# Splitting the mixer's output projection into high and low parts, with its weights loaded in chunks

## The chip, the cores and the metric

The kernel runs on one core of one Trainium2 chip. The metric is the time of one execution in microseconds (us) on the device; the lower the better. The engines of the core run side by side and wait for each other through semaphores: TensorE (PE, with its weight loads shown as PEld), VectorE (DVE), ScalarE (ACT), GpSimd (POOL) and SyncE (SP), which here only issues transfers.

## What is computed

One layer of a hybrid diffusion backbone over 128 context and 1024 latent tokens (1152 rows of 1024 features, nine tiles of 128 rows). A mixer of two kinds of heads produces 1024 features per token; they pass one output projection and a gated residual. Then comes a norm, the router of a mixture of 64 experts (top 8 per token), the experts, and a last norm. The part of the reference that matters here:

```
mix = jnp.concatenate([y_ml, y_rg], axis=-1).astype(x.dtype) @ lp['w_out']
x = x + g1 * mix

hn2 = rmsnorm(x, lp['norm2']) * (1 + sc2) + sh2
y = moe(hn2.reshape(B * T, D_MODEL), lp['router_w'], ...)
x = x + g2 * y
```

All of it is float32. `w_out` is 1024 x 1024.

## The kernel before

The program is a row of stages, each a block that all engines enter and leave together: the first norm, the RG-LRU heads, the mLSTM heads, `stage_route` (projection, residual, second norm, router, and the table that lists each expert's tokens), `stage_experts`, and `stage_final`. The change is in `stage_route` alone. Its tiles of 128 tokens are numbered t = 0 to 8; the mixer's output lies in on-chip memory as `m.yT`, features on partitions.

Each engine of the stage runs its own list in the order in which it is written, and these lists meet at semaphores:

- SP issues one load of the whole of `w_out` (`wo`, 4 MB), then x of tile 0, six rows of modulation spread over the partitions (gate, shift, scale), the norm's weights `n2row`, the router's weights and bias. The latter nine loads count on one semaphore (`s_in`). Then for each tile it loads x of the next and stores the new x (semaphore `x2_new`) and the normed tile `hn` (`hn_new`).
- TensorE runs `mix(t)`, the projection of tile t: 16 float32 matmuls of 128x128 by 128x512 (two halves of the columns, eight slices of the features), into a pair of banks that alternates with t. Each float32 matmul appears in the trace as two records. In pass t TensorE does `mix(t + 1)`, then eight transposes of `hn` of tile t, the eight router matmuls, and `places(t - 1)`, two small matmuls that count tokens per expert. `mix(0)` and the wait for `s_in` stand ahead of the loop.
- ScalarE in pass t does the sum of squares of the new x of tile t (`sq`, line 1282), copies the two banks of transposes, does the exponential of the router's scores (`ex`, line 1290) and copies the counts (`rank`, line 1276).
- VectorE in pass t does `residual(t + 1)` (lines 1321 to 1329: gate times projection, add x, wait for the sum of squares, a reciprocal root by Newton steps on 128x1 numbers, two passes over 128x1024 for the norm), then `pick(t)` (the choice of experts, from line 1339) and `slots(t - 1)` (the places in the list, to line 1385). `residual(0)` stands ahead of the loop.
- GpSimd clears the experts' accumulator in DRAM once two projections are done, and from then on scatters the list's entries, eight indirect transfers per tile.

So `residual(t + 1)` waits for `mix(t + 1)`, and the transposes of tile t wait for `residual(t)`.

The experts already use the form that the change brings to the projection: a float32 matrix is rounded to `float32r` by a ScalarE copy ("high"), VectorE subtracts that from the original ("low", line 1715), and TensorE adds three products, high x high, high x low and low x high (line 1614).

Of the kernel before, what the change touches and what calls it, by code (L numbers as in the profile page):

```python
# [10 lines left out]
F32 = mybir.dt.float32  # L11
# [3 lines left out]
ALU = mybir.AluOpType  # L15
# [1095 lines left out]
def stage_route(nc, a, m):  # L1111
# [4 lines left out]
    with ExitStack() as ctx:  # L1116
        sb = lambda name, shape, dt=F32: ctx.enter_context(nc.sbuf_tensor(name, shape, dt))
        sem = lambda name: ctx.enter_context(nc.semaphore(name))
        wo = sb("wo", [P, KT, D])
        gate, scale, shift = ([sb(f"{n}2_{s}", [P, D]) for s in range(2)] for n in ("gate", "scale", "shift"))  # L1120
        n2row = sb("n2row", [P, D])
        x = [sb(f"x2_{j}", [P, D]) for j in range(2)]
        hn = [sb(f"hn2_{j}", [P, D]) for j in range(2)]
        sq = sb("sq4", [P, D])
        hT = [sb(f"hT4_{j}", [P, KT, P]) for j in range(2)]
        rw, rbias = sb("rw", [P, KT, NE]), sb("rbias", [P, NE])
        ss, rs, rt = sb("ss4", [P, NT]), sb("rs4", [P, 1]), sb("rt4", [P, 1])
# [15 lines left out]
        before = [sb(f"before{j}", [P, NE], BF16) for j in range(2)]  # L1143
        trib, onesb = sb("trib", [P, P], BF16), sb("onesb", [P, P], BF16)
        nb, incl, cnt = sb("nb", [P, NE]), sb("incl", [P, NE]), sb("cnt", [P, NE])
        blk, first, zero = sb("blk", [P, 4]), sb("first", [P, 1]), sb("zero", [P, D])
        s_entry, s_slots = [sem(f"st_entry{j}") for j in range(2)], sem("ld_slots")
        slotted = sem("slotted")
        wsum = sb("wsum", [P, 1])
        full, free = sem("full4"), sem("free4")  # L1150
        dch = sem("dve_chain4")
        s_wo, s_in, s_x = sem("ld_wo"), sem("ld_route"), [sem(f"ld_x2_{j}") for j in range(2)]
        s_x2, s_hn = [sem(f"st_x2_{j}") for j in range(2)], [sem(f"st_hn2_{j}") for j in range(2)]
        s_zero, zero_set = sem("st_zero"), sem("zero_set")
        mixed, x2_new, x2_sq, hn_new, picked, cnt_in = (sem(n) for n in (
# [3 lines left out]
        @block.sync  # L1159
        def _(sp):  # L1160
            def load_x(t):
                if t >= 2:
                    sp.wait_ge(hn_new, t - 1)
                    sp.wait_ge(s_x2[t % 2], 16 * (t // 2))
                sp.dma_start(x[t % 2][:, :], m.x1[t * P:(t + 1) * P, :]).then_inc(s_x[t % 2], 16)

            def store(t):
                rows = slice(t * P, (t + 1) * P)
                sp.wait_ge(x2_new, t + 1)
                sp.dma_start(m.x2[rows, :], x[t % 2][:, :]).then_inc(s_x2[t % 2], 16)  # L1170
                sp.wait_ge(hn_new, t + 1)
                sp.dma_start(m.hn2[rows, :], hn[t % 2][:, :]).then_inc(s_hn[t % 2], 16)

            sp.dma_start(wo[:, :, :], a["w_out"][0].rearrange("(k p) n -> p k n", p=P)).then_inc(s_wo, 16)
            load_x(0)
            n_in = 0
            for s in range(2):
                for dst, part in ((gate, 2), (shift, 3), (scale, 4)):
                    sp.dma_start(dst[s][:, :], m.mods[s:s + 1, part * D:(part + 1) * D].to_broadcast([P, D])).then_inc(s_in, 16)
                    n_in += 1  # L1180
            sp.dma_start(n2row[:, :], a["norm2"].to_broadcast([P, D])).then_inc(s_in, 16)
            sp.dma_start(rw[:, :, :], a["router_w"][0].rearrange("(k p) n -> p k n", p=P)).then_inc(s_in, 16)
            sp.dma_start(rbias[:, :], a["router_bias"].to_broadcast([P, NE])).then_inc(s_in, 16)
            m.n_route = 16 * (n_in + 3)
            for t in range(1, NT):
                load_x(t)
                store(t - 1)
            store(NT - 1)
            for j in range(2):
                n = (NT + 1 - j) // 2  # L1190
                sp.wait_ge(s_x2[j], 16 * n)
                sp.wait_ge(s_hn[j], 16 * n)

        @block.gpsimd
        def _(pool):

            pool.memset(zero[:, :], 0.0).then_inc(zero_set, 1)  # L1197
            pool.wait_ge(zero_set, 1)
            pool.wait_ge(mixed, 2)
            for t in range(ROWS // P):  # L1200
                pool.dma_start(m.yacc[t * P:(t + 1) * P, :], zero[:, :]).then_inc(s_zero, 16)
            pool.dma_start(m.hn2[N:ROWS, :], zero[:, :]).then_inc(s_zero, 16)
            pool.wait_ge(s_zero, 16 * (ROWS // P + 1))
            slot_rows = m.table.rearrange("p c w -> (p c) w")
            for t in range(NT):
                pool.wait_ge(slotted, t + 1)
                for c in range(8):
                    pool.indirect_dma_start(slot_rows, bass.IndirectOffsetOnAxis(ap=at_slot[t % 2][:, c:c + 1], axis=0),
                                            entries[t % 2][:, c, :], None).then_inc(s_entry[t % 2], 16)
            for j in range(2):  # L1210
                pool.wait_ge(s_entry[j], 128 * ((NT + 1 - j) // 2))
            pool.dma_start(m.slots, m.table).then_inc(s_slots, 16)
            pool.wait_ge(s_slots, 16)

        @block.tensor
        def _(pe):
            ring = Ring(pe, m.ring, full, free)

            def mix(t):
                if t >= 2:  # L1220
                    pe.wait_ge(x2_new, t - 1)
                for half in range(2):
                    bank = m.banks[2 + 2 * (t % 2) + half]
                    for k in range(KT):
                        mm = pe.matmul(bank[:, :], m.yT[:, k, t * P:(t + 1) * P], wo[:, k, half * 512:(half + 1) * 512],  # L1225
                                       start=(k == 0), stop=(k == KT - 1))
                mm.then_inc(mixed, 1)

            def places(t):

                bank = ring.fill()
                pe.wait_ge(picked, t + 1)
                pe.matmul(bank[:, 0:NE], trib[:, :], maskb[t % 2][:, :], start=True, stop=False)
                ring.filled(pe.matmul(bank[:, 0:NE], onesb[:, :], before[t % 2][:, :], start=False, stop=True))

            pe.wait_ge(s_wo, 16)
            mix(0)
            pe.wait_ge(s_in, m.n_route)
            for t in range(NT):
                if t + 1 < NT:  # L1240
                    mix(t + 1)
                pe.wait_ge(hn_new, t + 1)
                for half in range(2):
                    bank = ring.fill()
                    for k in range(4):
                        kk = 4 * half + k
                        mm = pe.transpose(bank[:, k * P:(k + 1) * P], hn[t % 2][:, kk * P:(kk + 1) * P], m.ident)
                    ring.filled(mm)
                bank = ring.fill()
                pe.wait_ge(free, ring.n)  # L1250
                for k in range(KT):
                    mm = pe.matmul(bank[:, 0:NE], hT[t % 2][:, k, :], rw[:, k, :], start=(k == 0), stop=(k == KT - 1))
                ring.filled(mm)
                if t >= 1:
                    places(t - 1)
            places(NT - 1)

            bank = ring.fill()
            pe.wait_ge(picked, NT + 1)
            ring.filled(pe.matmul(bank[:, 0:NE], onesb[:, :], before[NT % 2][:, :], start=True, stop=True))  # L1260

            bank = ring.fill()
            pe.wait_ge(cnt_in, 1)
            for j in range(4):
                mm = pe.transpose(bank[0:1, j * P:(j + 1) * P], blk[:, j:j + 1], m.ident)
            ring.filled(mm)

        @block.scalar
        def _(act):
            ring = Ring(act, m.ring, full, free)  # L1270

            def place_out(t):
# [2 lines left out]
                    act.wait_ge(slotted, t - 1)  # L1275
                ring.drained(act.activation(rank[t % 2][:, :], bank[:, 0:NE], ACT.Copy))

            for t in range(NT):
                act.wait_ge(x2_new, t + 1)
                if t >= 1:  # L1280
                    act.wait_ge(x2_sq, t)
                act.activation(sq[:, :], x[t % 2][:, :], ACT.Square, accum_out=ss[:, t:t + 1]).then_inc(x2_sq, 1)
                for half in range(2):
                    bank = ring.drain()
                    ring.drained(act.activation(hT[t % 2][:, 4 * half:4 * half + 4, :],
                                                bank[:, :].rearrange("p (k n) -> p k n", k=4), ACT.Copy))
                bank = ring.drain()
                if t >= 2:
                    act.wait_ge(picked, t - 1)
                ring.drained(act.activation(ex[t % 2][:, :], bank[:, 0:NE], ACT.Exp, scale=-1.0))  # L1290
                if t >= 1:
                    place_out(t - 1)
# [6 lines left out]
        @block.vector  # L1299
        def _(dve):  # L1300
            link = Chain(dve, dch)
            link(dve.tensor_copy(trib[:, :], m.tri))
            link(dve.tensor_copy(onesb[:, :], m.ones))
            link(dve.memset(before[0][:, :], 0.0))
# [84 lines left out]
            for t in range(NT):  # L1389
                if t + 1 < NT:  # L1390
                    residual(t + 1)
                pick(t)
                if t >= 1:
                    slots(t - 1)
# [486 lines left out]
```

## Time and profile before

| | |
|---|---|
| median of 3 runs | 2541.48 us (2539.81 to 2545.29) |
| the profiled execution: its own time | 2549.39 us |
| the profiled execution: its span | 2547.6 us |
| mean granted TensorE clock | 0.909 of full speed |
| busy: PE, DVE, ACT, POOL | 81%, 50%, 40%, 28% of the span |
| `stage_route`, from its first load to the first load of the experts | 952.5 to 1197.8 us of the span |
| the projection's matmuls (line 1225) | 965.5 to 1121.5 us |
| the experts | from 1197.8 us to about 2450 us |

The profile is of one execution that took 7.9 us more than the median; a difference read from it is added to the median. Times in the rows further down are us from the span's start. A bracket at a row's end is the time that the engine was idle before it, with what ended the wait. An engine name with a q (SPq) is the engine's queue, and a DMA row there is an issue, not the transfer. Ends of matmuls are modelled, so their starts are used for pacing.

### The profile page before, as it was taken

To read this page: it belongs to the slowest core of one execution; us is meant where nothing else is said; L and a number is where in the kernel's file an instruction comes from. 1 tells how busy PE (TensorE), PEld (TensorE's weight loads), DVE (VectorE), ACT (ScalarE), POOL (GpSimd) and SP (SyncE) were. 2 spreads that over 40 slices of the span, in tenths; PEclk is the share of its full clock that TensorE was granted. 3 is DMA by queue.
4 is the path that set the end of the run, shared out by engine and by line. 5 is a ranking of instruction groups with operands and counts; after the bars stand their busy time and mean duration, and the time that the engine had idled before them with its cause. 6 is when DMAs were issued, how large, how long until landed. Compare 5 with 4: busy or idle time off the path is not lost. (4 is left out here: it accounts for less than half of the span.)

```text
span 2547.6 us, 30701 instructions
## 1 busy us (share of the span) xinstructions
PE 2070.8 (81%) x8155; PEld 1358.9 (53%) x8156; DVE 1286.5 (50%) x2145; ACT 1012.6 (40%) x1458; POOL 720.8 (28%) x648
## 2 busy tenths in 40 slices
PE   2786988599867768970999999999999999999950
PEld 0232433346766754440667666667666666666730
DVE  1546443300254563883555545555555555555647
ACT  0334343100111220110666556566666555555631
POOL 4010010000000000444234544443445444544430
PEclk8788999799978888985999999999999999999975
DMA  9322120110000007222996998877888999997454
GB/s 259 121 74 69 66 100 0 59 45 20 23 3 1 1 7 287 76 75 81 333 297 176 312 344 250 291 206 198 247 247 256 301 305 298 313 293 204 105 148 173
DMA packets 114241, 424.52 MB, mean 167 GB/s; under 512 B 22933, under 2 KB 37269, under 8 KB 89229
## 3 DMA queue, kind: packets, MB, share of 16 engines
q1 hardware_dynamic: 62508, 261.05, 27.8%
q0 software_dynamic: 51376, 162.80, 25.4%
q8 instruction: 27, 0.44, 0.1%
q14 instruction: 26, 0.21, 0.0%
q10 hardware_dynamic: 304, 0.02, 0.0%
HBM read 338.68 MB, written 85.66 MB: 167 GB/s over the span
## 5 line engine op out<-in xcount | busy, mean ns | idle before, releaser
L1715 DVE TENSOR_TENSOR wupl<-w,wuph 128x2048 fp32r<-128x2048 f32 x232 | 521.3, 2289 | 547.3 <-ACT wuph L1681 547.3
L1681 ACT ACTIVATE wuph<-w 128x2048 fp32r x232 | 432.0, 1916 | 38.8 <-SPq L1511 36.5
L1632 PE MATMUL bank<-w,hT 128*128 x912 | 416.0, 599 | 0.9 <-issue 0.3
L1614 PE MATMUL bank<-wuph,xTh 128*128 128x512 f32 x920 | 369.9, 402 | 20.2 <-DVE xTl L1724 19.9
L1614 PE MATMUL bank<-wuph,xTl 128*128 128x512 f32 x920 | 361.4, 393 | 0.0
L1614 PE MATMUL bank<-wupl,xTh 128*128 128x512 f32 x920 | 360.5, 392 | 0.0
L1632 PEld LDWEIGHTS bank<-w,hT 128*128 128x128 f32 x912 | 165.6, 192 | 170.9 <-issue 170.8
L1566 POOL DMA_INDIRECT xg<-hn_scratch,idx_g x118 | 212.1, 1798 | 96.0 <-POOL idx_g L1558 93.1
L1574 POOL DMA_INDIRECT yacc_scratch<-y,idx_s x114 | 185.2, 1624 | 114.8 <-ACT y L1672 67.0
L1671 ACT ACTIVATE y<-bank 128x512 f32<-128x512 f32 x114 | 68.2, 598 | 358.1 <-POOLq L1571 203.7
L1614 PEld LDWEIGHTS bank<-wuph,xTh 128*128 128x128 f32 x920 | 174.2, 189 | 58.7 <-issue 25.1
L1614 PEld LDWEIGHTS bank<-wuph,xTl 128*128 128x128 f32 x920 | 173.3, 188 | 37.2
L1614 PEld LDWEIGHTS bank<-wupl,xTh 128*128 128x128 f32 x920 | 173.7, 189 | 33.7
L1601 PE MATMUL bank<-cst,xg 128*128 128x128 f32 x928 | 126.5, 280 | 70.7 <-DMA xg<-hn_scratch,idx_g 68.1
L1558 POOL COPY idx_s<-shared 128x1 int32 x114 | 53.8, 472 | 443.3 <-DMA yacc_scratch<-y,idx_s 438.4
L1558 POOL COPY idx_g<-shared 128x1 int32 x118 | 161.0, 1364 | 51.3 <-PE bank L1601 37.9
L1601 PEld LDWEIGHTS bank<-cst,xg 128*128 128x128 f32 x928 | 120.9, 193 | 89.0 <-DMA xg<-hn_scratch,idx_g 81.7
L1724 DVE TENSOR_TENSOR xTl<-bank,xTh 128x512 fp32r<-128x512 f32 x232 | 148.9, 684 | 16.9 <-ACT xTh L1656 16.8
L932 PE MATMUL bank<-hnT,wg 128*128 128x512 f32 (+1 forms) x384 | 127.0, 494 | 33.1 <-DMA wg<-in_w_in 32.2
L1225 PE MATMUL bank<-wo,yT 128*128 128x512 f32 x288 | 130.1, 612 | 14.5 <-DMA wo<-in_w_out 14.5
L1197 POOL MEMSET zero<- 128x1024 f32 x1 | 1.0, 951 | 484.1 <-POOLq L853 484.1
L1061 DVE SCALAR_TENSOR_TENSOR eb<-bank,cols,cst 128x128 f32<-128x128 f32 x72 | 20.3, 345 | 225.7 <-PE bank L966 225.5
(319 smaller groups left out, 2624.7 us busy)
## 6 DMA issues: line engine op xcount, KB each, us to landing
w<-in_exp_w SPq DMA_DIRECT2D x192, 1024.0 KB
wada<-in_w_ada POOLq DMA_DIRECT2D x16, 1024.0 KB, 5.9
wg<-in_w_in SPq DMA_DIRECT2D x12, 1024.0 KB, 5.5
x<-x_scratch SPq DMA_DIRECT2D x18, 512.0 KB, 4.1
wada<-in_w_ada SPq DMA_DIRECT2D x4, 2048.0 KB, 22.5
yacc_scratch<-zero POOLq DMA_DIRECT2D x10, 512.0 KB, 9.1
x_scratch<-x SPq DMA_DIRECT2D x9, 512.0 KB
hn_scratch<-hn SPq DMA_DIRECT2D x9, 512.0 KB
```

Of the source, the lines that this page charges most:

```text
L932: mm = pe.matmul(bank[:, 0:nt], wg[g % NW][:, k, (mt % 2) * P:(mt % 2 + 1) * P], m.hnT[:, k, t0:t0 + nt], start=(k == 0), stop=(k == KT - 1))
L1225: mm = pe.matmul(bank[:, :], m.yT[:, k, t * P:(t + 1) * P], wo[:, k, half * 512:(half + 1) * 512], start=(k == 0), stop=(k == KT - 1))
L1558: pool.tensor_copy(dst[:, :], m.slots[:, bass.ds(c, 1), 0:1].rearrange("p c w -> p (c w)")).then_inc(listed, 1)
L1566: pool.indirect_dma_start(xg[j][:, :], None, m.hn2, bass.IndirectOffsetOnAxis(ap=idx_g[j][:, :], axis=0)).then_inc(gathered[j], 16)
L1574: pool.indirect_dma_start(m.yacc, bass.IndirectOffsetOnAxis(ap=idx_s[:, :], axis=0), y[j][:, :], None, compute_op=ALU.add).then_inc(scatte ...
L1601: mm = pe.transpose(b_turn[k // 4][:, (k % 4) * P:(k % 4 + 1) * P], xg[j][:, k:D:KT], m.ident)
L1614: mm = pe.matmul(b_up[j][:, :], x[:, k, :], w[:, :, k, :], start=(k == 0 and i == 0), stop=(k == KT - 1 and i == 2))
L1632: mm = pe.matmul(b_down[half][:, :], hT[:, i, :], w2[:, bass.ds(slot, 1), i, half * 512:(half + 1) * 512].rearrange("p s n -> p (s n)"), s ...
L1671: act.activation(y[j][:, 0:512], b_down[0][:, :], ACT.Copy)
L1681: act.activation(part13(wup[j][0], half), raw13(e % WSLOT, half), ACT.Copy).then_inc(w_high, 1)
L1715: dve.tensor_tensor(part13(wup[j][1], half), raw13(e % WSLOT, half), part13(wup[j][0], half).bitcast(F32), ALU.subtract).then_inc(w_low, 1)
L1724: ins = dve.tensor_tensor(xT[j][1][:, 4 * i:4 * i + 4, :], b_turn[i][:, :].rearrange("p (k n) -> p k n", k=4), xT[j][0][:, 4 * i:4 * i + 4 ...
```

## The change

The projection's two operands are each split into a high part rounded to `float32r` and a low part, the rest, and `mix(t)` adds three `float32r` products in the place of one float32 product: 48 matmuls of 128x128 by 128x512 per tile instead of 16. All of it stays in `stage_route`:

- `wo` becomes two buffers of 128x1024 (`NS = 2`). SP loads `w_out` in eight chunks of 512 KB; from the third on, each waits until the low part of the chunk that held its buffer is made. All other loads of SP stand behind these.
- ScalarE makes `wo_h` from each chunk, VectorE `wo_l`; `mix(0)` waits for `wo_low` chunk by chunk.
- `mix_high(t)` on ScalarE and `mix_low(t)` on VectorE, 128x1024 each, make the two parts of the tile of `m.yT`; `mix(t)` waits for `y_low`. For tiles 0 and 1 they stand ahead of the loops; in pass t each engine makes those of tile t + 2.
- To make room, `n2row` shares the memory of `hn[1]`, the squares go to a bfloat16 buffer, and the zeros that GpSimd writes are 512 wide, read twice.

```diff
-            sp.dma_start(wo[:, :, :], a["w_out"][0].rearrange("(k p) n -> p k n", p=P)).then_inc(s_wo, 16)
+            for k in range(KT):
+                if k >= NS:
+                    sp.wait_ge(wo_low, k - NS + 1)
+                sp.dma_start(wo[k % NS][:, :], a["w_out"][0, k * P:(k + 1) * P, :]).then_inc(s_wo[k % NS], 16)
             load_x(0)
...
-                pool.dma_start(m.yacc[t * P:(t + 1) * P, :], zero[:, :]).then_inc(s_zero, 16)
+                pool.dma_start(m.yacc[t * P:(t + 1) * P, :].rearrange("p (h n) -> p h n", h=2), zero[:, :].unsqueeze(1).to_broadcast([P, 2, 512])).then_inc(s_zero, 16)
...
             def mix(t):
                 if t >= 2:
                     pe.wait_ge(x2_new, t - 1)
-                for half in range(2):
-                    bank = m.banks[2 + 2 * (t % 2) + half]
-                    for k in range(KT):
-                        mm = pe.matmul(bank[:, :], m.yT[:, k, t * P:(t + 1) * P], wo[:, k, half * 512:(half + 1) * 512],
-                                       start=(k == 0), stop=(k == KT - 1))
+                pe.wait_ge(y_low, t + 1)
+                yh, yl = y_h[t % 2], y_l[t % 2]
+                for k in range(KT):
+                    if t == 0:
+                        pe.wait_ge(wo_low, k + 1)
+                    for half in range(2):
+                        c = slice(half * 512, (half + 1) * 512)
+                        for q, (y, w) in enumerate(((yh, wo_h), (yh, wo_l), (yl, wo_h))):
+                            mm = pe.matmul(m.banks[2 + 2 * (t % 2) + half][:, :], y[:, k, :], w[:, k, c],
+                                           start=(k == 0 and q == 0), stop=(k == KT - 1 and q == 2))
                 mm.then_inc(mixed, 1)
...
-            pe.wait_ge(s_wo, 16)
             mix(0)
             pe.wait_ge(s_in, m.n_route)
...
+            def mix_high(t):
+                if t >= 2:
+                    act.wait_ge(mixed, t - 1)
+                act.activation(y_h[t % 2][:, :, :], m.yT[:, :, t * P:(t + 1) * P], ACT.Copy).then_inc(y_high, 1)
+
+            mix_high(0)
+            for k in range(KT):
+                act.wait_ge(s_wo[k % NS], 16 * (k // NS + 1))
+                act.activation(wo_h[:, k, :], wo[k % NS][:, :], ACT.Copy).then_inc(wo_high, 1)
+            mix_high(1)
             for t in range(NT):
+                if t + 2 < NT:
+                    mix_high(t + 2)
                 act.wait_ge(x2_new, t + 1)
...
+            def mix_low(t):
+                dve.wait_ge(y_high, t + 1)
+                dve.tensor_tensor(y_l[t % 2][:, :, :], m.yT[:, :, t * P:(t + 1) * P], y_h[t % 2][:, :, :].bitcast(F32),
+                                  ALU.subtract).then_inc(y_low, 1)
+
+            mix_low(0)
+            for k in range(KT):
+                dve.wait_ge(wo_high, k + 1)
+                dve.tensor_tensor(wo_l[:, k, :], wo[k % NS][:, :], wo_h[:, k, :].bitcast(F32), ALU.subtract).then_inc(wo_low, 1)
+            mix_low(1)
...
             for t in range(NT):
                 if t + 1 < NT:
                     residual(t + 1)
+                if t + 2 < NT:
+                    mix_low(t + 2)
                 pick(t)
                 if t >= 1:
                     slots(t - 1)
```

ScalarE's list of passes 1 and 2 (`sq` the squares, `hT` the transposes' copies, `rt_ex` the exponential, `rank` the counts), before:

```order
L1282 ACTIVATE sq,ss<-x_1 128x1024 [waits x2_sq,x2_new]
L1285 ACTIVATE hT_1<-bank 128x512 [waits full4] x2
L1290 ACTIVATE rt_ex<-bank 128x64 [waits full4]
L1276 ACTIVATE rank<-bank 128x64 [waits full4]
L1282 ACTIVATE sq,ss<-x_0 128x1024 [waits x2_sq,x2_new]
```

and of the change:

```order
L1292 ACTIVATE yh_1<-yT 128x1024 [waits mixed]
L1305 ACTIVATE sq,ss<-x_1 128x1024 [waits x2_sq,x2_new]
L1308 ACTIVATE hT_1<-bank 128x512 [waits full4] x2
L1313 ACTIVATE rt_ex<-bank 128x64 [waits full4]
L1287 ACTIVATE rank<-bank 128x64 [waits full4]
L1292 ACTIVATE yh_0<-yT 128x1024 [waits mixed]
L1305 ACTIVATE sq,ss<-x_0 128x1024 [waits x2_sq,x2_new]
```

The high part of tile t + 2 (`yh`) now stands between the copies of pass t - 1 and the squares of pass t.

VectorE's list in the change, from the last two steps of `residual(7)` to the first of `pick(6)`; before, `rt_sc` came right behind the step on `shift`:

```order
994 L1361 SCALAR_TENSOR_TENSOR hn_1<-x_1,rs,scale_1 128x1024 [waits dve_chain4]
995 L1362 TENSOR_TENSOR hn_1<-hn_1,shift_1 128x1024 [waits dve_chain4]
996 L1327 TENSOR_TENSOR yl_0<-yT,yh_0 128x1024 [waits mix_high,hn2_new]
997 L1372 TENSOR_SCALAR rt_sc<-rt_ex 128x64 [waits free4]
998 L1373 RECIPROCAL rt_sc<-rt_sc 128x64 [waits dve_chain4]
```

The low part of tile 8 (`yl`), for which `mix(8)` waits, stands behind the whole of `residual(7)` and ahead of `pick(6)`.

SP's list at the start of the stage, before:

```order
41 L1174 DMA wo<-in_w_out 128x8x1024
42 L1165 DMA x_0<-x_scratch 128x1024
43 L1179 DMA gate_0<-mods_scratch 128x1024
```

and of the change:

```order
41 L1181 DMA wo<-in_w_out 128x1024 x2
42 L1181 DMA wo<-in_w_out 128x1024 [waits wo_low] x6
43 L1169 DMA x_0<-x_scratch 128x1024
44 L1186 DMA gate_0<-mods_scratch 128x1024
```

The loads of x, gate and the rest now stand behind six issues that wait for VectorE.

## Rows read from the trace of the kernel before

**Rows 1.** Loop stretch: us, busy (count) PE, PEld, DVE, ACT, POOL; clock, DMA, GB/s
```profile
1040.00:1060.00 20.00, 19.17 (x65) 9.92 (x64) 16.92 (x67) 2.57 (x6) 9.57 (x10) 1.00 0.24 79
```
**Rows 2.** The first step of residual, line 1321: whom its 18 instructions waited for (us, times)
```profile
  PE bank L1225: 8.1, 3
```
**Rows 3.** VectorE in order of time, one pass: start, duration, line, operation
```profile
1072.93 1.29 DVE L1321 TENSOR_TENSOR hn<-bank,gate 128x512 f32<-128x512 f32 x2
1074.25 1.23 DVE L1323 TENSOR_TENSOR x<-x,hn 128x1024 f32<-128x1024 f32 x1
...
1076.69 0.15 DVE L1326 TENSOR_SCALAR ss<-ss 128x1 f32<-128x1 f32 x1 [1.21 <-ACT sq L1282]
...
1082.42 0.20 DVE L1339 TENSOR_SCALAR rt_sc<-rt_ex 128x64 f32<-128x64 f32 x1
...
1092.23 1.29 DVE L1321 TENSOR_TENSOR hn<-bank,gate 128x512 f32<-128x512 f32 x2
```
**Rows 4.** TensorE in order of time, one pass
```profile
1066.27 1.04 PE L1247 MATMUL bank<-cst,hn 128*128 128x128 f32 x8
...
1070.00 13.98 PE L1225 MATMUL bank<-wo,yT 128*128 128x512 f32 x32
1083.82 1.04 PE L1247 MATMUL bank<-cst,hn 128*128 128x128 f32 x8
```
**Rows 5.** All engines early in the loop, where ScalarE's squares came late
```profile
1013.63 1.04 PE L1247 MATMUL bank<-cst,hn 128*128 128x128 f32 x8
...
1017.51 0.22 ACT L1290 ACTIVATE rt_ex<-bank 128x64 f32<-128x64 f32 x1 [2.15 <-PE bank L1252]
...
1017.73 1.06 ACT L1282 ACTIVATE sq<-x 128x1024 f32<-128x1024 f32 x1
...
1024.57 0.20 DVE L1339 TENSOR_SCALAR rt_sc<-rt_ex 128x64 f32<-128x64 f32 x1
```
**Rows 6.** The experts' three products on TensorE: the first of 24 and what follows them
```profile
1717.94 0.48 PE L1614 MATMUL bank<-wuph,xTh 128*128 128x512 f32 x1
...
1723.52 1.05 PE L1601 MATMUL bank<-cst,xg 128*128 128x128 f32 x8
```
**Rows 7.** The same matmuls early in the experts' stage, after a wait of TensorE
```profile
1224.29 0.79 PE L1614 MATMUL bank<-wuph,xTh 128*128 128x512 f32 x1
...
1227.01 0.63 PE L1614 MATMUL bank<-wuph,xTh 128*128 128x512 f32 x1
1227.43 0.54 PE L1614 MATMUL bank<-wupl,xTh 128*128 128x512 f32 x1
```
**Rows 8.** Stretches of 3 us, columns as in the first group: the stage's start, behind the last projection
```profile
970.00:973.00 3.00, 3.00 (x7) 1.25 (x6) 0.00 (x0) 0.00 (x0) 0.00 (x0) 0.71 1.02 406
...
1126.00:1129.00 3.00, 0.27 (x2) 0.13 (x2) 2.62 (x13) 0.22 (x1) 0.00 (x0) 0.50 0.00 0
```
**Rows 9.** The page's part 5, the experts' split of 128x2048: us busy, mean ns; idle
```profile
L1715 DVE TENSOR_TENSOR wupl<-w,wuph 128x2048 fp32r<-128x2048 f32 x232 | 521.3, 2289 | 547.3 <-ACT wuph L1681 547.3
L1681 ACT ACTIVATE wuph<-w 128x2048 fp32r x232 | 432.0, 1916 | 38.8 <-SPq L1511 36.5
```
**Rows 10.** The stage's start in order of time
```profile
952.52 0.38 SPq L1174 DMA_DIRECT2D wo<-in_w_out  x1
...
965.54 30.79 PE L1225 MATMUL bank<-wo,yT 128*128 128x512 f32 x64 [14.51 <-DMA wo<-in_w_out]
...
977.66 2.49 DVE L1309 SCALAR_TENSOR_TENSOR scale<-scale,n2row 128x1024 f32<-128x1024 f32 x2 [23.41 <-DMA rbias<-in_router_bias]
```
**Rows 11.** Transfers issued in the stage: count, KB each, median us to landing
```profile
x<-x_scratch SPq DMA_DIRECT2D x9, 512.0 KB, 4.3
```
**Rows 12.** The last tile: its squares, and its transposes and exponential
```profile
1133.41 1.06 ACT L1282 ACTIVATE sq<-x 128x1024 f32<-128x1024 f32 x1 [6.13 <-DVE x L1323]
...
1140.27 1.97 PE L1247 MATMUL bank<-cst,hn 128*128 128x128 f32 x8 [13.25 <-DVE hn L1329]
...
1146.70 0.22 ACT L1290 ACTIVATE rt_ex<-bank 128x64 f32<-128x64 f32 x1 [3.83 <-PE bank L1252]
```

More of the change, by code:

```diff
@@ L1118, in stage_route @@
         sem = lambda name: ctx.enter_context(nc.semaphore(name))
-        wo = sb("wo", [P, KT, D])
+        NS = 2
+        wo = [sb(f"wo{j}", [P, D]) for j in range(NS)]
+        wo_h, wo_l = (sb(f"wo_{part}", [P, KT, D], F32R) for part in ("high", "low"))
+        y_h, y_l = ([sb(f"y{part}4_{j}", [P, KT, P], F32R) for j in range(2)] for part in "hl")
+        wo_high, wo_low, y_high, y_low = (sem(n) for n in ("wo_high", "wo_low", "mix_high", "mix_low"))
         gate, scale, shift = ([sb(f"{n}2_{s}", [P, D]) for s in range(2)] for n in ("gate", "scale", "shift"))
-        n2row = sb("n2row", [P, D])
         x = [sb(f"x2_{j}", [P, D]) for j in range(2)]
         hn = [sb(f"hn2_{j}", [P, D]) for j in range(2)]
-        sq = sb("sq4", [P, D])
+        n2row = hn[1]
+        sq = sb("sq4", [P, D], BF16)
         hT = [sb(f"hT4_{j}", [P, KT, P]) for j in range(2)]
@@ L1145, in stage_route @@
         nb, incl, cnt = sb("nb", [P, NE]), sb("incl", [P, NE]), sb("cnt", [P, NE])
-        blk, first, zero = sb("blk", [P, 4]), sb("first", [P, 1]), sb("zero", [P, D])
+        blk, first, zero = sb("blk", [P, 4]), sb("first", [P, 1]), sb("zero", [P, 512])
         s_entry, s_slots = [sem(f"st_entry{j}") for j in range(2)], sem("ld_slots")
@@ L1151, in stage_route @@
         dch = sem("dve_chain4")
-        s_wo, s_in, s_x = sem("ld_wo"), sem("ld_route"), [sem(f"ld_x2_{j}") for j in range(2)]
+        s_wo, s_in, s_x = [sem(f"ld_wo{j}") for j in range(NS)], sem("ld_route"), [sem(f"ld_x2_{j}") for j in range(2)]
         s_x2, s_hn = [sem(f"st_x2_{j}") for j in range(2)], [sem(f"st_hn2_{j}") for j in range(2)]
@@ L1200, in _ @@
             for t in range(ROWS // P):
-                pool.dma_start(m.yacc[t * P:(t + 1) * P, :], zero[:, :]).then_inc(s_zero, 16)
-            pool.dma_start(m.hn2[N:ROWS, :], zero[:, :]).then_inc(s_zero, 16)
+                pool.dma_start(m.yacc[t * P:(t + 1) * P, :].rearrange("p (h n) -> p h n", h=2), zero[:, :].unsqueeze(1).to_broadcast([P, 2, 512])).then_inc(s_zero, 16)
+            pool.dma_start(m.hn2[N:ROWS, :].rearrange("p (h n) -> p h n", h=2), zero[:, :].unsqueeze(1).to_broadcast([P, 2, 512])).then_inc(s_zero, 16)
             pool.wait_ge(s_zero, 16 * (ROWS // P + 1))
```

## The prediction, made before the change was run

> **What bounds the kernel now.** I read the profile from the stage inwards. The change touches only the stage from 952.5 us to the barrier ahead of the experts, so I ask which engine sets the pace there. Busy time misleads: in a stretch of the loop TensorE is busy 19.17 of 20 us and VectorE 16.92 [rows 1], so TensorE looks like the bound. The waits say otherwise. The first step of `residual` waited for TensorE three times in nine, 8.1 us in all [rows 2]. In the middle of the loop VectorE goes from one `residual` to the next without waiting for TensorE, at 1072.93 and 1092.23: 19.3 us per pass [rows 3]. TensorE needs less, 17.6 us from transposes to transposes, of which the projection is 13.8 [rows 4]; it runs ahead of VectorE until it is done. So in the loop **VectorE's chain is the bound**: `residual` 9.5 us (1072.93 to 1082.42), then `pick` and `slots` 9.8 us (1082.42 to 1092.23) [rows 3]. A cheaper projection alone buys nothing there; only the first tiles wait for it.
>
> **The change part by part.** I call M(t) the moment at which `mix(t)` is done and the transposes behind it start on TensorE.
>
> *The matmuls.* 24 rounded matmuls of the same size take 1717.94 to 1723.52, 0.2325 us each [rows 6]; `mix` has 48, so 11.1 us at the full clock instead of 13.8. That is a gain of 2.7 us on an engine that was not the bound.
>
> *The new wait.* `mix(t + 1)` needs `mix_low(t + 1)`, which VectorE does only after `residual(t)`, and `residual(t + 1)` needs `mix(t + 1)`. What was an engine running ahead becomes one ring: `residual`, `mix_low`, `mix`, `residual`. Only `pick` and `slots` (9.8 us) lie beside `mix`, and `mix` is longer. So nothing on TensorE runs ahead any more, and a second thing comes late. ScalarE's list in a pass is transposes' copies, exponential, counts, `mix_high`, squares. The copies come after M(t), because TensorE does the transposes after `mix(t)`. `residual(t)` starts at the same moment and needs the squares; queued ahead of them are now all these and `mix_high`. The trace shows that queue where TensorE was late in the old kernel too: transposes at 1013.63, exponential at 1017.51 (+3.9), squares at 1017.73 (+4.1) [rows 5].
>
> *The sum of one pass*, from M(t):
> - to the squares: 4.1 [rows 5], and 1.0 for `mix_high` (half of 1916 ns for twice the width [rows 9]): 5.1.
> - squares to the end of `residual`: 1017.73 to 1024.57, 6.8 [rows 5]: 11.9.
> - `mix_low`, 128x1024 on VectorE: 1.23, as the float32 addition of that size on line 1323 [rows 3]; half of the experts' 2289 ns would be 1.15 [rows 9]. I take the former: 13.2.
> - `mix(t + 1)`: 11.1 us at the full clock, but TensorE has done its transposes and router by +3.8 and then stands still for 9.4 us.
>
> *The clock.* After the last projection, with little work, the granted clock is 0.50 in 1126 to 1129 [rows 8], the level of 1.2 GHz; when TensorE works again at 1140.27 the same transposes take 1.97 us, twice the 1.04 [rows 12, 4]. After a long idle the stage's own first burst began at 965.54 [rows 10] and was still at half for part of 970 to 973, 0.71 on average [rows 8]: 0.58 of 3 us at half, so to about 971.7, 6.2 us. After a short wait the rounded matmuls, from 1224.29, stood at 0.42 us each until about 1227.7: 3.4 us [rows 7]. A matmul of 0.42 instead of 0.2325 us makes 0.45 us late for each us at half; 3.4 to 6.2 us at half are 1.5 to 2.8 us. I take 2.3, nearer the upper end, as the idle of 9.4 us is nearer to the long one: `mix` 13.4.
>
> The Trainium skill, page "TensorE: Matmul & The Clock Gate", section "HAM oscillation — how this bites in real kernels", warns of just such a loop: bursts of matmuls with waits between them start at the low clock each time, again and again. It speaks against this change. The rows above agree for single bursts; no row here shows a loop of such length, and without the rule and those rows the sum would be that of rival B.
>
> So a pass is 13.2 + 13.4 = **26.6 us against 19.3**. `pick` and `slots` end at 13.2 + 9.8 = 23.0, hidden; they cost nothing until `mix` is below 9.8.
>
> *The start.* SP's loads of x, gates and the rest stand behind six chunk issues that wait for VectorE. One buffer's round: landing 4.3 (512 KB, [rows 11]), high 1.0, low 1.23, some 0.4 for semaphores and issue: 6.9. Three rounds and the second chunk's turn behind the first (1.2): chunk 7 is issued at 952.9 + 20.7 + 1.2 = 974.8. Before, all of `wo` had landed at 965.54 and the other loads 12.1 us later, at 977.66 [rows 10]. Now they begin to move at 974.8 + 1.5 and land 12.1 us later: 988.4. Bounds: 977.7, if the chunks hold up nothing, and 992, if each landing takes 1.2 us more. `mix(0)` follows the chunks and is done by about 983. `mix(1)` waits for these loads in TensorE's list: 988.4, at the low clock first, so M(1) = 988.4 + 13.4 = 1001.8. VectorE, which makes the scales (2.49 [rows 10]) and `residual(0)` (9.5), comes to 1000.4: no more than `mix(1)`.
>
> The Trainium skill, page "DMA: Bandwidth & Descriptors", section "Anatomy of one DMA — SWDGE (gpsimd) path", gives 2.0 us plus the bytes at 436 GB/s for one transfer there: 3.2 us for a chunk, an estimate. By it a round would be 5.8 us and the forecast 3.3 us lower; the row's 4.3 is what this trace measured on SP's queue, and stands.
>
> *The whole.* Seven passes from M(1) to M(8): one without the counts' copy (26.5), five of 26.6, the last without `mix_high` (25.6): 185.1, so M(8) = 1186.9. From there the tail is as before: the squares of tile 8 at +4.1, 1191.0, against 1133.4 before [rows 12]. What follows them, VectorE's `pick` and `slots`, the scatter, the barrier, is unchanged, as are all experts. The difference is **+57.6 us**. Against the profiled execution's 2549.4 that makes 2607.0; that one stood 7.9 above the median, so on the median of 2541.5 it is 2599.1.
>
> *Edits at nothing.* The bfloat16 squares and the shared `n2row` (VectorE reads it before it writes `hn[1]`, in its own order) change no wait. The zeros read twice move the same bytes, behind `mix(1)`, with GpSimd idle until the first `slots`; if their cover went, it would be the load of x for tile 2, due only at M(2), some 26 us later.
>
> **The rivals.**
> - *B, the clock stays high.* For it: in the old loop it is 1.00 with TensorE at work all the time [rows 1]. Against it: 0.50 as soon as TensorE pauses [rows 8]. Eight mixes less 2.3 each: 18.4 less, 2581.
> - *C, the clock stays low through every burst.* Mixes of 48 x 0.42 [rows 7] = 20.2, 6.8 more, and the exponential at +6.4 (1140.27 to 1146.70 [rows 12]) instead of +3.9, 2.5 more: eight times 9.3 is 74, 2673. Against it: a dense burst recovered after 3.4 and 6.2 us [rows 7, 8].
> - *D, the rounded products are no cheaper than float32 in this shape*, so that the change doesn't do what it says: 48 x 13.8/16 = 41.4 us a tile, 28 more, eight times: 2823. Against it: the same instruction in the experts [rows 6].
> - *E, faster: TensorE is the bound.* If busy time were right, each pass would be as long as TensorE's work and would lose 2.7 us with the shorter mixes: 8 x 2.7 = 22 less, 2520. It decides from the point where `mix` of a pass ends after VectorE's `slots` in the old kernel; the trace has that three times, 8.1 us in all [rows 2], and not in the middle [rows 3].
>
> **How the numbers follow.** The forecast has 0.76, B 0.10, C 0.06, D 0.03, E 0.03, and 0.02 stay for a start gained that just pays for the passes, no change. Predicted is the forecast, 2599. Its own spread: the low clock 8 x 0.7 = 5.6 either way, the loads' landing -10.7 to +3.6, runs a few us: 2580 to 2612. B lies at its edge; with an early start it would be 2570. Upwards I go to where the transposes and router also fall to the low clock, 2.5 us in eight passes, 2619, and some us for the landing: 2570 to 2625. Faster and slower mean by over 0.2%, 5 us, about what a measurement of this kernel can tell from no change: faster 0.03, same 0.02, slower 0.95.
>
> **What would show it.** In the changed kernel's trace: `residual`'s first step waits for TensorE in every pass, not in three; `mix` starts behind `mix_low`, some 26.6 us apart, with the granted clock at 0.50 at its start and 1.00 at its end; the squares come about 5 us after the transposes' start, behind `mix_high`; `mix(1)` starts near 988 with the landing of the router's bias. I am wrong if VectorE passes from `slots` to `residual` without waiting, if the passes are under 23 us, or if the difference lies outside this stage.

## The result, and the profile after

| | |
|---|---|
| changed kernel, median | 2597.62 us (2593.83 to 2600.96, 4 runs) |
| kernel before, beside it | 2543.39 us (2539.81 to 2546.66, 4 runs) |
| ratio | 1.0213, 95% interval 1.0191 to 1.0236 |
| the profiled execution after | 2599.57 us, span 2597.8 us, mean granted clock 0.899 |
| `stage_route`, first load to the experts' first load | 948.16 to 1247.02: 298.9 us, 245.3 before |

The change costs 54 us (2% of 2543), and the stage alone is 53.5 us longer. Differences below are a ratio less one, times 2541.5. A time "in" is counted from the stage's first load.

The first step of `residual`, now line 1354, whom its 18 instructions waited for (us, times), after:

```profile
  PE bank L1237: 32.8, 8
```

It is the row that answers to [rows 2]: three waits were 8.1 us, now all but one tile waits. The stretch of the loop that answers to [rows 1], same columns, after:

```profile
1040.00:1060.00 20.00, 13.49 (x68) 11.11 (x66) 10.90 (x42) 3.40 (x7) 8.63 (x8) 0.84 0.08 27
```

TensorE and VectorE are both less busy than before (19.17 and 16.92): neither is the bound, the ring between them is. TensorE in order of time, after (start, duration, line; in the bracket the wait ahead of it and what ended it):

```profile
984.17 0.80 PE L1237 MATMUL bank<-wo_high,yh 128*128 128x512 f32 x1 [8.74 <-DMA rbias<-in_router_bias]
...
1036.71 0.77 PE L1237 MATMUL bank<-wo_high,yh 128*128 128x512 f32 x1 [9.37 <-DVE yl L1327]
1050.43 1.03 PE L1258 MATMUL bank<-cst,hn 128*128 128x128 f32 x8
...
1063.68 0.77 PE L1237 MATMUL bank<-wo_high,yh 128*128 128x512 f32 x1 [9.35 <-DVE yl L1327]
1077.52 1.03 PE L1258 MATMUL bank<-cst,hn 128*128 128x128 f32 x8
...
1090.78 0.77 PE L1237 MATMUL bank<-wo_high,yh 128*128 128x512 f32 x1 [9.37 <-DVE yl L1327]
```

From transposes to transposes it is now 27.1 us (1050.43 to 1077.52), where [rows 4] had 17.6. `mix` starts behind `yl` each time, after a wait of 9.4 us. ScalarE and VectorE in the same pass, after:

```profile
1078.15 1.09 ACT L1308 ACTIVATE hT<-bank 128x512 f32<-128x512 f32 x2 [21.53 <-PE bank L1258]
1081.39 0.22 ACT L1313 ACTIVATE rt_ex<-bank 128x64 f32<-128x64 f32 x1 [2.15 <-PE bank L1263]
1081.51 0.22 ACT L1287 ACTIVATE rank<-bank 128x64 f32<-128x64 f32 x1
1081.61 1.06 ACT L1292 ACTIVATE yh<-yT 128x1024 fp32r<-128x1024 f32 x1
1082.56 1.06 ACT L1305 ACTIVATE sq<-x 128x1024 bf16<-128x1024 f32 x1
```

```profile
1077.77 1.29 DVE L1354 TENSOR_TENSOR hn<-bank,gate 128x512 f32<-128x512 f32 x2 [4.56 <-PE bank L1237]
...
1083.74 0.15 DVE L1359 TENSOR_SCALAR ss<-ss 128x1 f32<-128x1 f32 x1 [3.42 <-ACT sq L1305]
...
1088.15 1.22 DVE L1362 TENSOR_TENSOR hn<-hn,shift 128x1024 f32<-128x1024 f32 x1
1089.41 1.22 DVE L1327 TENSOR_TENSOR yl<-yT,yh 128x1024 fp32r<-128x1024 f32 x1
1090.55 0.19 DVE L1372 TENSOR_SCALAR rt_sc<-rt_ex 128x64 f32<-128x64 f32 x1
```

Read as one ring: transposes 1077.52, squares 1082.56 (+5.0, behind exponential, counts and the high part), end of `residual` 1089.4, low part, `mix` at 1090.78 (+13.3). VectorE waits 4.56 for the product and 3.42 for the squares, [rows 3] had only a wait of 1.21 for the squares. The clock over one wait and the burst behind it, columns as in [rows 1], after:

```profile
1056.00:1059.00 3.00, 0.00 (x0) 0.00 (x0) 1.93 (x13) 0.62 (x2) 1.55 (x2) 0.52 0.02 1
...
1065.00:1068.00 3.00, 3.00 (x8) 2.31 (x7) 2.59 (x17) 0.00 (x0) 0.00 (x0) 0.50 0.41 143
1068.00:1071.00 3.00, 3.00 (x11) 2.32 (x10) 2.59 (x14) 0.00 (x0) 0.00 (x0) 0.70 0.00 0
1071.00:1074.00 3.00, 3.00 (x15) 2.49 (x14) 2.12 (x4) 0.00 (x0) 0.51 (x1) 1.00 0.00 0
```

The level is 0.50 (1.2 GHz) during the wait and for the first part of each product, then 1.00.

### The profile page after: what moved, and what is told of

The parts are those of the page before. It is cut to its first block and busy times, and to the rows that moved or that the text cites. A ratio compares the mean times of both kernels' runs of the same rounds, so it can differ in the third digit from the quotient of the medians.

```text
span 2597.8 us, 31039 instructions
## 1 busy us (share of the span) xinstructions
PE 2057.8 (79%) x8299; PEld 1392.6 (54%) x8300; DVE 1305.2 (50%) x2162; ACT 1028.8 (40%) x1475; POOL 717.4 (28%) x648
## 5 line engine op out<-in xcount | busy, mean ns | idle before, releaser
L1593 POOL COPY idx_g<-shared 128x1 int32 x118 | 166.5, 1411 | 51.6 <-PE bank L1636 38.2
L1237 PE MATMUL bank<-wo_high,yh 128*128 128x512 f32 x144 | 66.2, 460 | 87.6 <-DVE yl L1327 64.5
L943 PE MATMUL bank<-wg,hnT 128*128 128x256 f32 x576 | 134.0, 395 | 0.4 <-PE bank L932 0.3
```

What stands on the lines that cost most here:

```text
L943: mm = pe.matmul(bank[:, j * 256:(j + 1) * 256], m.hnT[:, k, t * P:(t + 1) * P], wg[(g + j) % NW][:, k, :], start=(k == 0), stop=(k == KT ...
L1593: pool.tensor_copy(dst[:, :], m.slots[:, bass.ds(c, 1), 0:1].rearrange("p c w -> p (c w)")).then_inc(listed, 1)
```

## The experiments

The theory is the ring: the order of VectorE's list makes the new wait, and the late squares and the low clock follow from it. The rivals were that the added work (splits, chunks) costs the time, or the loads at the start.

**The wait alone, without the split (`wait_alone`).** In the kernel before, the wait of `mix(t)` is made as late as `mix_low` makes it, nothing else:

```diff
-                    pe.wait_ge(x2_new, t - 1)
+                    pe.wait_ge(hn_new, t)
```

> The kernel before, float32 products, no split and no chunks; only the projection of tile t (from tile 2 on) now waits until residual of tile t - 1 is done, which is about where the change makes it wait. Ring theory (mine): the wait alone makes the pass a ring. From the transposes' start: squares at +4.1, end of residual at +10.9, projection 13.8 plus some 2.2 us for the low clock at its start, a pass of about 27 us instead of 19.3; 55 us more than before, about 2599, the same as the whole change, with none of its work. Rival (the added work costs the time: the subtractions on VectorE, the copies on ScalarE, three products): no added work here, so no change, 2543.

2601.7 us, ratio 1.0243 (1.0221 to 1.0266): +62 us. Whom line 1321 waited for:

```profile
  PE bank L1225: 58.8, 9
```

One semaphore is enough for the whole loss, with none of the added work. A pass is 27.3 us here against 26.3 in the mean of the change: its products take 16.4 us and those of the change 13.2, while the change has some 2.3 us more from the transposes to the next product. The start is shorter: x of tile 2 is stored 73.3 us in, in the change 78.1. The length of the stage comes out the same, 300.2 us and 298.9. What the added work costs by itself, the next run shows.

**The split, without the ring (`low_first`).** The low part ahead of the residual:

```diff
-                if t + 1 < NT:
-                    residual(t + 1)
                 if t + 2 < NT:
                     mix_low(t + 2)
+                if t + 1 < NT:
+                    residual(t + 1)
```

> The changed kernel, all of its work kept; only mix_low of tile t + 2 moves ahead of residual of tile t + 1 in VectorE's list. Ring theory: TensorE can run ahead again, mix lies beside residual, pick and slots; the squares no longer queue. A pass is VectorE's own 19.3 + 1.2 = 20.5 us; the squares of tile 8 come 46 us earlier than in the changed kernel: 2552. The waits of residual for TensorE go from eight to one or two. Rival (added work): the same instructions, so no change, about 2598.

2550.07 us, 1.0045 (1.0032 to 1.0058): +11 us. `residual` waits for TensorE nowhere. VectorE, one pass:

```profile
1034.48 1.22 DVE L1327 TENSOR_TENSOR yl<-yT,yh 128x1024 fp32r<-128x1024 f32 x1
1035.62 1.28 DVE L1354 TENSOR_TENSOR hn<-bank,gate 128x512 f32<-128x512 f32 x2
...
1039.39 0.15 DVE L1359 TENSOR_SCALAR ss<-ss 128x1 f32<-128x1 f32 x1 [1.21 <-ACT sq L1305]
...
1054.91 1.22 DVE L1327 TENSOR_TENSOR yl<-yT,yh 128x1024 fp32r<-128x1024 f32 x1
```

A pass is 20.4 us: before's 19.3 and the subtraction. Two lines exchanged give back some 43 of 54 us. Of the 11 that stay, 5.1 are the start: x of tile 2 is stored 69.0 us in (63.9 before). From there to x of tile 8 it is 121.3 us against 117.0, 4.3 more: five of the six passes hold a subtraction, and the first pass of the kernel before was itself long, 20.5. The sum, 9.4, lies within the interval (8 to 15).

**Late squares (`squares_first`).** ScalarE does the squares of tile t + 1 ahead of the copies of tile t:

```diff
+            squares(0)
             for t in range(NT):
                 if t + 2 < NT:
                     mix_high(t + 2)
+                if t + 1 < NT:
+                    squares(t + 1)
```

> The changed kernel; in ScalarE's list the squares of tile t + 1 move ahead of the transposes' copies of pass t, mix_high stays where it is. Ring theory with its second part (the squares queue behind the copies, the exponential, the counts and mix_high): squares at +2.8 instead of +5.1 in six passes and +4.1 in two, 16 us less than the changed kernel, 2581. If ScalarE's queue were not on the path (only the wait for mix_low counts), or if the added work is what costs: no change, 2598.

2578.74 us, 1.0168 (1.0144 to 1.0192): +43 us. A pass is 24.0 (26.3 in the mean after). The late squares were a part of the loss, as expected, and all of their delay comes back: they start 2.8 us after the transposes instead of 5.0, and the next product 11.05 us after them (1068.65 to 1079.70) instead of 13.26. The stage is 15.8 us shorter than in the change (283.0 us), where 16 were forecast; by the ratios it is 11, each with some 6 us either way. Now the copies are late; the router waits 4.07 us for them and finds the low clock (3.64 us, in the change 1.97), but it is done ahead of the wait for `yl` and so not on the path. TensorE:

```profile
1068.65 1.03 PE L1258 MATMUL bank<-cst,hn 128*128 128x128 f32 x8
1073.76 3.64 PE L1263 MATMUL bank<-rw,hT 128*128 128x64 f32 x16 [4.07 <-ACT hT L1313]
...
1079.70 0.77 PE L1237 MATMUL bank<-wo_high,yh 128*128 128x512 f32 x1 [2.19 <-DVE yl L1332]
```

**The clock (`keep_warm`).** TensorE does 38 products into a bank that nobody reads while it waits:

```diff
+                if t + 2 < NT:
+                    for _ in range(38):
+                        pe.matmul(m.banks[6][:, :], wo_h[:, 0, 0:P], wo_h[:, 0, 0:512], start=True, stop=True)
```

> The changed kernel plus 38 rounded matmuls of 128x512 per pass that nobody reads, put on TensorE between places and the next mix, where it stands still; 8.7 us of work in a gap of 9.3. Ring theory with its third part (each mix begins at the low clock): mix goes from about 13.2 to 11.0 us, seven times, 15 us less than the changed kernel, 2582, with the granted clock at 1.00 through the loop. If the low clock is not on the path: no change, 2598. If the added matmuls hold mix up: up to 0.5 us a pass more.

2583.15 us, 1.0178 (1.0158 to 1.0198): +45 us. The work that nobody reads makes the kernel faster than the change as it stands. A pass is 24.3 (1059.94 to 1084.20), `mix` takes 11.0 us, and the granted clock is 1.00 from 1040 to 1108. The stage is 14.0 us shorter than in the change (284.8 us), forecast 15; by the ratios 9:

```profile
1059.94 0.47 PE L1237 MATMUL bank<-wo_high,yh 128*128 128x512 f32 x1 [0.63 <-DVE yl L1330]
...
1084.20 0.47 PE L1237 MATMUL bank<-wo_high,yh 128*128 128x512 f32 x1 [0.63 <-DVE yl L1330]
```

**Both together (`ring_bare`).** To `squares_first` come 15 such products ahead of the router and 14 behind the places:

```diff
+                if t >= 1 and t + 2 < NT:
+                    for _ in range(15):
+                        pe.matmul(m.banks[6][:, :], wo_h[:, 0, 0:P], wo_h[:, 0, 0:512], start=True, stop=True)
                 bank = ring.fill()
```

> The changed kernel with the squares ahead of the copies and, between transposes and router (15) and behind places (14), rounded matmuls that nobody reads. What is left of the loss is the ring alone: residual 9.6, mix_low 1.2, mix 11.0, a pass of 21.9 us instead of 26.3, 32 us less than the changed kernel with the tail: 2566. If the two parts of the loss (squares, clock) were one and the same, as much as either alone: 2580.

2569.52 us, 1.0114 (1.0097 to 1.0131): +29 us. By the ratios it is 25 less than the change, where the two alone were 11 and 9; by the length of the stage 27.4 (271.5 us), where they were 15.8 and 14.0. So the parts add up to within a few us and are not one and the same. What is left is the ring itself with the subtraction, passes of 22.1 us (21.9 forecast), and the start: x of tile 2 is stored 77.2 us in.

**The start: loads ahead of the chunks (`loads_first`, then `low_loads_first` and `low_qpool`).** x and the nine other loads behind the first two chunks, ahead of the other six:

```diff
+            chunk(0)
+            chunk(1)
             load_x(0)
...
             m.n_route = 16 * (n_in + 3)
+            for k in range(NS, KT):
+                chunk(k)
```

> The changed kernel; SP issues the nine loads of x, gates, norm and router behind the first two chunks and ahead of the other six. Ring theory (the start costs little by itself: TensorE's mix(1) waits for these loads, 36 us into the stage): they land some 16 us into the stage, the chunks follow every 2.8 us, mix(0) is done near 34, mix(1) near 45 instead of 48.8; the passes stay. 3 us less than the changed kernel, 2594. Rival (the loss lies at the start, in chunks that hold up all else): 10 to 20 us less.

2600.77 us, 1.0236 (1.0217 to 1.0256): no gain, a miss. The loads land some 17 us in instead of 36, but the third chunk waits behind them. ScalarE's high parts of the weights:

```profile
951.91 1.06 ACT L1302 ACTIVATE wo_high<-wo 128x1024 fp32r<-128x1024 f32 x1 [0.74 <-DMA wo<-in_w_out]
965.73 1.06 ACT L1302 ACTIVATE wo_high<-wo 128x1024 fp32r<-128x1024 f32 x1 [12.76 <-DMA wo<-in_w_out]
```

The last part of `mix(0)` then starts 35.1 us in, and M(2) comes at 75.0 in (75.3 after). With the low part first as well, it is the same again.

> The changed kernel with both: mix_low ahead of residual, and the nine loads ahead of the last six chunks. Nothing of the work is left out. Passes of VectorE's 20.4 us and the start 3 us shorter: 2547, still 4 to 8 above the kernel before, since seven subtractions of 1.2 us lie on VectorE's chain. Rival (start and passes hide each other): 2550, as with mix_low moved alone.

2553.82 us, 1.0047 (1.003 to 1.0064), where `low_first` gave 1.0045: no gain, another miss. Nor does it help to issue the loads from GpSimd's queue beside the chunks:

```diff
-                    sp.dma_start(dst[s][:, :], m.mods[s:s + 1, part * D:(part + 1) * D].to_broadcast([P, D])).then_inc(s_in, 16)
+                    pool.dma_start(dst[s][:, :], m.mods[s:s + 1, part * D:(part + 1) * D].to_broadcast([P, D])).then_inc(s_in, 16)
```

> low_first (the subtraction of tile t + 2 ahead of the residual of tile t + 1; 2550.1 where the kernel before gave 2538.5, so 11.6 over it) with the nine loads of the routing stage issued from GpSimd's queue at the start of the stage, so that they stand behind no chunk issue on SyncE. If the first product of a tile waits for the loads because they start late, it begins about 28 us into the stage instead of 36 and the kernel is 7 to 9 us shorter: about 2544. Rival: the loads and the chunks have the same bytes to move however they are issued, as in loads_first (2600.8, no gain), and the time stays near 2552.

2552.99 us, 1.0044 (1.0028 to 1.0061): the rival held. The chunks landed in 5.1 us instead of 3.3 (medians), and x of tile 2 is stored 68.9 us in, as in `low_first` (69.0). In these three runs, with two buffers, the order of the issues only exchanges which transfer is late.

**The subtraction on GpSimd.** VectorE is relieved of the subtraction of tiles 2 to 8; `low_pool` (with the loads as in `loads_first`) has it one tile ahead in GpSimd's list, behind eight scatters, and `low_pool2` two. The edit of `low_pool2`:

```diff
             for t in range(NT):
+                if t + 4 < NT:
+                    mix_low(t + 4)
                 pool.wait_ge(slotted, t + 1)
```

> As the kernel with both moves, but the subtraction of tiles 2 to 8 is done by GpSimd, between its scatters, and no longer by VectorE. No row shows GpSimd subtracting 128x1024; it has some 9 us free in a pass. If it takes less and doesn't slow VectorE, a pass is VectorE's old 19.3 us: seven times 1.2 less than with both moves, 2539, at or a little under the kernel before. If it takes longer than that or holds up VectorE's reads, 2550 to 2600.

2586.38 us, 1.0166 (1.0144 to 1.0188), a miss: the subtraction stands behind the scatters, and the ring runs over GpSimd. TensorE:

```profile
1055.37 0.77 PE L1251 MATMUL bank<-wo_high,yh 128*128 128x512 f32 x1 [12.91 <-POOL yl L1218]
```

> The subtraction of tiles 2 to 8 on GpSimd, one tile further ahead than in low_pool: those of tiles 2 and 3 stand ahead of the loop, and that of tile t + 4 stands in GpSimd's list ahead of the wait for the slots of tile t. VectorE then has no subtraction in the loop (before's pass of 19.3 us again). If what held low_pool up (2586.4) was the place behind the eight scatters, no product waits for GpSimd and the pass is 19.3 us: about 2545, the 5 us of the later start of the first tiles being left over. Rival: GpSimd is late still, or slows VectorE's own instructions: 2555 or more.

2570.57 us, 1.0107 (1.009 to 1.0123): +27, the rival. No product of the later passes waits for GpSimd, yet a pass is 21.8 us. GpSimd, then VectorE:

```profile
1056.97 2.38 POOL L1213 TENSOR_TENSOR yl<-yT,yh 128x1024 fp32r<-128x1024 f32 x1
```

```profile
1037.36 0.17 DVE L1388 TENSOR_TENSOR rt_gs<-rt_top 128x8 f32<-128x8 f32 x1
...
1056.64 2.75 DVE L1388 TENSOR_TENSOR rt_gs<-rt_top 128x8 f32<-128x8 f32 x1
1059.42 0.17 DVE L1389 MAX8 rt_gr<-rt_gs 128x8 f32<-128x8 f32 x1
```

An addition of 128x8, 0.17 us, takes 2.75 while GpSimd subtracts, and ends with it (1059.39 and 1059.35). So do the later three such additions that the trace shows. VectorE pays 2.6 us a pass to be spared 1.22. The Trainium skill, page "SBUF — State Buffer", section "SBUF: two separate sides", says that VectorE and GpSimd share a pair of ports as an exclusive lock, which the one that starts first holds for the whole instruction, and that a VectorE operation with two inputs from this memory is among those concerned. The trace agrees in size, 2.75 us against 2.38, but not in order: VectorE's row starts 0.33 us ahead of GpSimd's (1056.64 and 1056.97), and by that rule it would have gone first. What holds the addition is therefore not shown; that it lasts as long as the subtraction is.

> low_pool2 with the nine loads issued from GpSimd's queue at the start of the stage, as in low_qpool. If both edits work, about 2536 to 2540, at or below the kernel before. If the start is set by bytes, as low_pool2.

2557.43 us, 1.0067 (1.0045 to 1.009): +17: `low_pool2` with the loads on GpSimd's queue, neither of the two forecasts. x of tile 2 is stored 71.4 us in instead of 75.4; the long additions stay (2.75 us). In the traces the stage is 3.2 us shorter (262.4 and 265.5), by the ratios the kernel is 10; the rest is not explained.

**A version that gives all of it back (`gap_four`).** The low part of the next tile goes where VectorE waits for the squares anyway, and the chunks get four buffers, two of them lent; TensorE waits for the loads only behind `mix(1)`:

```diff
+        wo_in = [wo[0], wo[1], x[1], hn[0]]
...
                 dve.tensor_tensor(x[t % 2][:, :], x[t % 2][:, :], h[:, :], ALU.add).then_inc(x2_new, 1)
+                if 1 <= t < NT - 1:
+                    mix_low(t + 1)
                 dve.wait_ge(x2_sq, t + 1)
```

> Two edits of the changed kernel, one for each rest that low_first left. In the loop: the subtraction of tile t + 2 stands inside the residual of tile t + 1, where VectorE waits 1.21 us for the squares in the kernel before, so a pass is 19.3 us again and not 20.4. At the start: four buffers for the chunks of the weights instead of two (x of tile 1 and hn of tile 0 lend their memory), so that the loads of the routing stage are issued some 10 us into the stage instead of 20 and land some 26 in instead of 36, and TensorE waits for these loads behind the product of tile 1, not ahead of it. x of tile 2 is then stored some 56 to 59 us into the stage (before: 63.9, as the shorter products no longer hold up the first tiles; low_first: 69.0), six passes of 19.3 follow: 5 to 8 us under the kernel before, about 2534 where that gives 2541. Rival: the start is set by the bytes that must come in, 7.5 MB, and not by the buffers: the start of low_first stays, and only 6 x 1.1 us of its 11.6 are won, about 2545.

2541.84 us (2535.87 to 2548.21, 12 runs), before 2541.85 (17 runs): ratio 0.9996 (0.9984 to 1.0008). No gain over the kernel before, but nothing of the 54 us is left. VectorE early in the stage:

```profile
975.95 2.48 DVE L1345 SCALAR_TENSOR_TENSOR scale<-scale,hn 128x1024 f32<-128x1024 f32 x2 [8.62 <-DMA rbias<-in_router_bias]
...
996.64 0.15 DVE L1364 TENSOR_SCALAR ss<-ss 128x1 f32<-128x1 f32 x1 [5.07 <-ACT sq L1308]
...
1013.69 0.15 DVE L1364 TENSOR_SCALAR ss<-ss 128x1 f32<-128x1 f32 x1 [2.13 <-ACT sq L1308]
...
1032.93 0.15 DVE L1364 TENSOR_SCALAR ss<-ss 128x1 f32<-128x1 f32 x1
```

The loads land 29.3 us in (36.0 after), and in the loop the wait for the squares is all but filled (none at 1032.93, 0.4 and 0.6 us in two later passes). The 5 to 8 us that were expected below the kernel before didn't come: x of tile 2 is stored 63.8 us in, as before, and not 56 to 59. Two things hold it to nearly the same moment. The squares of tile 1 stand behind exponential and high part, and VectorE waits 5.07 us for them. And `mix(2)` stands in TensorE's list behind the transposes and the router of tile 0, which wait for `residual(0)` and so for the loads:

```profile
990.72 3.65 PE L1266 MATMUL bank<-rw,hT 128*128 128x64 f32 x16 [0.78 <-ACT hT L1311]
994.13 0.77 PE L1239 MATMUL bank<-wo_high,yh 128*128 128x512 f32 x1
```

It starts at the low clock and is done at 1007.47, 0.4 us before `residual(2)` starts (1007.88). The squares of tile 1 ahead of the copies would so have won at most these 0.4 us, an estimate from the two times. The wait of 2.13 us for the squares of tile 2 lies behind x of tile 2 and lengthens the next pass to 21.3 us. Moving either was not tried.

## Why the prediction was right, and which of its steps missed

- *VectorE's chain was the bound*: shown by `low_first`. With an earlier low part `residual` never waits for TensorE, a pass is 19.3 us and the subtraction, and the shorter products bring nothing; rival E falls.
- *The ring*: 13.2 us from M(t) to the next `mix` forecast, 13.26 measured (1077.52 to 1090.78), the squares at 5.1 forecast and 5.04 measured.
- *`mix` of 13.4*: 12.3 to 13.8 for tiles 2 to 8, 13.2 in the mean, and 12.74 for `mix(1)`. At the full clock it was 10.9 (48 x 0.2275) and not 11.1, so the low clock took 1.4 to 2.9 us, in the mean the 2.3 that were forecast; the bounds were 1.5 to 2.8. That the mean is met owes something to luck, as 2.3 was a choice between the bounds; what makes it differ from pass to pass, no run shows. Rival B falls with the granted clock of 0.50 at the start of each product, and C with the 1.00 at its end; `keep_warm` shows what B would have been, a pass of 24.3. The Trainium skill, page "TensorE: Matmul & The Clock Gate", section "HAM oscillation — how this bites in real kernels", has bursts with waits between them start at the low clock each time. The trace agrees: 0.50 at the start of all eight products behind a wait of 8.4 to 9.4 us.
- *A pass of 26.6*: 25.0 to 27.1, seven of them 184.4 us (996.91 to 1181.31) against 185.1.
- *The start* came out right by two errors. A chunk landed in 3.3 us, not 4.3; that term was mis-sized. Rounds were 5.6 us for two chunks (high parts 2.8 apart), and the last chunk was issued 19.7 us in, not 22.3. But the nine loads then took 16 us to land, not 13.6. `mix(1)` started 36.0 us in, forecast 35.9. The chunks' transfers, after (count, KB, median us to landing):

```profile
wo<-in_w_out SPq DMA_DIRECT2D x8, 512.0 KB, 3.3
```

  The Trainium skill, page "DMA: Bandwidth & Descriptors", section "Anatomy of one DMA — SWDGE (gpsimd) path", gives the 2.0 us plus bytes at 436 GB/s that the prediction weighed, an estimate of 3.2 us for a chunk. The trace agrees with its 3.3, though on SP's queue, and it was nearer than the row that I took.

- *The whole*: +57.6 forecast for the squares of tile 8; they came at 1185.40, 237.2 us in, 56.4 later than before. The median moved by 54 (interval 48 to 60). What follows in the stage, from those squares to the first load of the experts, was forecast as unchanged and took 61.6 us instead of 64.4. The 2.8 us belong to the one profiled execution of the kernel before: VectorE stands still three times there, 2.73 us in all, behind its own instructions. The traces of all other kernels have no such waits in that part and take 61.5 to 62.4 us for it, `wait_alone` with the same code 61.7. So that term held, and the 53.5 us by which the stage grew in the traces are rather 56. What made VectorE stand still is open. VectorE, before:

```profile
1170.20 0.23 DVE L1377 MAX8 top_place<-place 128x8 f32<-128x64 f32 x1 [1.18 <-DVE place L1376]
...
1171.66 0.17 DVE L1381 CAST entries<-cst 128x8 int32<-128x8 f32 x1 [1.02 <-DVE at_slot L1380]
1172.36 0.69 DVE L1382 TENSOR_TENSOR same<-place,top_place 128x512 f32<-128x512 f32 x1 [0.53 <-DVE entries L1381]
```

## What to carry to other kernels

Before an operand gets a new preparation step, ask behind which work that step stands in its engine's list. If it stands behind the step that consumes the product before, two engines that overlapped become one ring, and the kernel gets slower although each product is cheaper. Put the step ahead of that consumer, or where its engine waits anyway: here the exchange of two lines was worth 43 us, and with the ring open again the cheaper products won nothing.

## What was not expected

- An addition of 128x8 on VectorE took 2.75 us instead of 0.17 under a GpSimd subtraction of 2.38 us, which is itself twice VectorE's 1.22.
- x and the nine other loads, 4.3 MB, took 16 us to land behind the chunks. With two buffers no order of issue made the start of the change or of `low_first` shorter; with four the loads landed 6.7 us earlier (29.3 us in, not 36.0).
